# Scan inverse: correction and inverse on opposite partitions, unit diagonal in the factor, both updates evicted as whole matrices, one of them by ScalarE

### Which function is being tuned?

```python
def _wkv7_scan(s0, r, w, k, v, a, b):
    def step(s, inp):
        r_t, w_t, k_t, v_t, a_t, b_t = inp
        sa = jnp.einsum('bhij,bhj->bhi', s, a_t)
        s = (s * w_t[:, :, None, :] + sa[..., None] * b_t[:, :, None, :]
             + v_t[..., None] * k_t[:, :, None, :])
        return s, jnp.einsum('bhij,bhj->bhi', s, r_t)
    ...
    s_final, ys = lax.scan(step, s0.astype(jnp.float32), xs)
    return jnp.swapaxes(ys, 0, 1), s_final
```

### What was edited?

- The correction `Y` and the transposed inverse `TI` move to the opposite partitions of a tile: part 0 and the product `TI` times `Y` go through a new `off_mm`, whose output lies on the other half; `Y` times `TI` stays with `pair_mm`. `TI` has its tiles swapped in pairs (`k ^ 1`), and gets a product of its own from PE in `factors`.
- The unit diagonal is kept in the factor `Mn` (inverted mask `lower`, identity added) and in the level masks, so that both products of part 1 are the new matrices and not increments. DVE copies `TT`; ACT copies `TI` (`inverse_level`). The separate additions `add_ti` and `start_ti` are gone.
- `Mn` is evicted and masked by DVE (before: copied by ACT). In `factors` PE makes `bonus`, `Mn` and `TI` first and the wide products after them.
- The three masked products for the reads move to later levels, after part 0; ACT's scaling of the rows of the chunk before (`y_scale`) is cut in two around the `TI` copies.

```diff
-            c[:, C_LVL + 64 * (n - 1):C_LVL + 64 * n] = pair
+            c[:, C_LVL + 64 * (n - 1):C_LVL + 64 * n] = pair | (s[:, None] == t)
...
+            def off_mm(o, lhs, rhs):
+                for e in (0, HS):
+                    ins = pe.matmul(o[HS - e:P - e], lhs[e:e + HS], rhs[e:e + HS], start=True, stop=True)
+                return ins
...
 PE, factors
+                pe.wait_ge(sm["rk_ready"], c + 1)
+                ...
+                for i, k in enumerate(pairs(g)):
+                    cross_mm(k, pbanks(g, 2, 3, i, CH), kkb[:, k, tokens(c)], ag[:, k, tokens(c)])
+                for i, k in enumerate(pairs(g)):
+                    ins = cross_mm(k + 1, pbanks(g, 3, 2, i, CH, TI_AT), kkb[:, k, tokens(c)], ag[:, k, tokens(c)])
+                ins.then_inc(mn_made[g], 1)
                 for at, src in ((0, ag), (2 * P, kb)):
...
 PE, level
+                if n > 1 and part == 1:
+                    tis[g] += 1
+                    pe.wait_ge(ti_done[g], tis[g])
                 for i, k in enumerate(pairs(g)):
                     if part == 0:
-                        ins = pair_mm(pbank(g, 2 if n == 1 else 3, i, CH), Mn[:, k, :], TT[:, k, :])
+                        ins = off_mm(pbank(g, 3, i, CH), Mn[:, k, :], TT[:, k, :])
                     else:
-                        ins = pair_mm(pbank(g, 3, i, CH), TI[:, k, :], Y[:, k, :])
+                        ins = off_mm(pbank(g, 3, i, CH), TI[:, k ^ 1, :], Y[:, k, :])
                         if not last:
-                            ins = pair_mm(pbank(g, 2, i, CH), Y[:, k, :], TI[:, k, :])
+                            ins = pair_mm(pbank(g, 2, i ^ 1, CH), Y[:, k, :], TI[:, k ^ 1, :])
...
 ACT
+            def inverse_level():
+                skip(1)
+                for g in range(2):
+                    turn(g)
+                    f(TI[:, 4 * g:4 * g + 4, :], bk(g, 2, 4, CH), ACT.Copy).then_inc(ti_done[g], 1)
...
 DVE, factors
+                dve.wait_ge(sm["bonus_ready"], 2 * c + g + 1)
+                seq(v.tensor_tensor(by_parity(Mn[:, k, :]), split_view(g, 2, 3, CH), lower..., ALU.mult))
+                seq(v.tensor_tensor(by_parity(TI[:, k, :]), split_view(g, 2, 3, CH, TI_AT), mask2(C_LOW1), ALU.mult))
                 turn(g)
                 seq(v.tensor_tensor(by_parity(TT[:, k, :]), split_view(g, 0, 1, P)[:, :, :, 0:CH], mask2(C_BD + 2 * CH), ALU.mult))
                 after()
-                fin(g, v.tensor_tensor(TT[:, k, :], TT[:, k, :], eye4, ALU.add))
-            def start_ti(g, c):
...
+                fin(g, v.tensor_tensor(MT[:, :, k, :], MT[:, :, k, :], eye4.unsqueeze(1).to_broadcast([P, 2, 4, CH]), ALU.add))
+                seq(v.tensor_tensor(TI[:, k, :], TI[:, k, :], eye4, ALU.add))
...
 DVE, level
                 else:
-                    fin(g, v.tensor_tensor(TT[:, k, :], TT[:, k, :], bk(g, 3, 4, CH), ALU.add))
-            def add_ti(g):
-                seq(v.tensor_tensor(TI[:, k, :], TI[:, k, :], bk(g, 2, 4, CH), ALU.add))
+                    fin(g, v.tensor_copy(TT[:, k, :], bk(g, 3, 4, CH)))
```

More of the change, by code:

```diff
@@ L294, in build @@
         MbTr, S, Rm, Vt, Bt, Ktk, SA = [small(A_H + KT * P + KT * CH * n, CH) for n in range(7)]
+        MT = arena[:, A_RING:A_RING + 2 * KT * CH].rearrange("p (v k n) -> p v k n", v=2, n=CH)
         Mn, TT, TI, Y, RT, YP = [small(A_RING + KT * CH * n, CH) for n in range(6)]
@@ L299, in build @@
         YT, Z1, Zt, VB = [tmp[:, n, 0:KT * CH].rearrange("p (k n) -> p k n", n=CH) for n in range(4)]
+        lower = hg[:, 0, SEQ:SEQ + CH]
         RK, Wt = [hg[:, n, 0:KT * CH].rearrange("p (k n) -> p k n", n=CH) for n in range(2)]
@@ L343, in build @@
         ev_done = [sem(f"ev_done{g}") for g in range(2)]
-        mn_ready = [sem(f"mn_ready{g}") for g in range(2)]
+        mn_made = [sem(f"mn_made{g}") for g in range(2)]
+        ti_done = [sem(f"ti_done{g}") for g in range(2)]
+        mr_ready = [sem(f"mr_ready{g}") for g in range(2)]
         y_read = [sem(f"y_read{g}") for g in range(2)]
@@ L362, in turned_at @@
         def turned_at(k):
-            return 2048 * (k // 4) + 512 * (k % 2) + CH * (k % 4 // 2)
+            return 2048 * (k // 4) + 512 * (k % 2) + P * (k % 4 // 2)
+        TI_AT = 2 * P + CH
         def by_parity(a):
@@ L831, in _ @@
             ev = [0, 0]
+            tis = [0, 0]
             def step(g, ins):
@@ L859, in factors @@
                     pe.wait_ge(y_read[g], c)
+                pe.wait_ge(sm["rk_ready"], c + 1)
+                for i, k in enumerate(pairs(g)):
+                    cross_mm(k, pbanks(g, 2, 3, i, 1, 2 * P), RK[:, k, :], pcol("rwkv_r_k", k))
+                for i, k in enumerate(pairs(g)):
+                    cross_mm(k, pbanks(g, 2, 3, i, CH), kkb[:, k, tokens(c)], ag[:, k, tokens(c)])
+                for i, k in enumerate(pairs(g)):
+                    ins = cross_mm(k + 1, pbanks(g, 3, 2, i, CH, TI_AT), kkb[:, k, tokens(c)], ag[:, k, tokens(c)])
+                ins.then_inc(mn_made[g], 1)
                 for at, src in ((0, ag), (2 * P, kb)):
@@ L862, in factors @@
                         o = pbanks(g, 0, 1, i, P, at).rearrange("p (v t) -> p v t", v=2)
[L863 to L868, removed]
+                        ins = cross_mm(k, o, src[:, k, tokens(c)], AR[:, k, :, tokens(c)])
                 step(g, ins)
@@ L879, in turn_back, with level @@
                 ins.then_inc(sm["zt_turned"], 1)
-            def level(g, c, n, last, part):
+            def level(g, n, last, part):
                 turn(g)
-                if n == 1 and part == 0:
-                    pe.wait_ge(mn_ready[g], c + 1)
+                if n > 1 and part == 1:
+                    tis[g] += 1
+                    pe.wait_ge(ti_done[g], tis[g])
                 for i, k in enumerate(pairs(g)):
                     if part == 0:
-                        ins = pair_mm(pbank(g, 2 if n == 1 else 3, i, CH), Mn[:, k, :], TT[:, k, :])
+                        ins = off_mm(pbank(g, 3, i, CH), Mn[:, k, :], TT[:, k, :])
                     else:
-                        ins = pair_mm(pbank(g, 3, i, CH), TI[:, k, :], Y[:, k, :])
+                        ins = off_mm(pbank(g, 3, i, CH), TI[:, k ^ 1, :], Y[:, k, :])
                         if not last:
-                            ins = pair_mm(pbank(g, 2, i, CH), Y[:, k, :], TI[:, k, :])
+                            ins = pair_mm(pbank(g, 2, i ^ 1, CH), Y[:, k, :], TI[:, k ^ 1, :])
                 step(g, ins)
@@ L897, in inverse @@
                         for g in range(2):
-                            level(g, c, n, n == levels - 1, part)
+                            level(g, n, n == levels - 1, part)
                     if n == 4 and c:
+                        for g in range(2):
+                            pe.wait_ge(mr_ready[g], c + 1)
                         turn_back(c - 1, turned_at)
@@ L1430, in _, with y_square @@
             f(Wt, ps[:, 0:KT * CH].rearrange("p (k n) -> p k n", n=CH), ACT.Copy).then_inc(sm["wt_ready"], 1)
-            def y_scale(c):
+            def y_square(c):
                 act.wait_ge(sm["yc_ready"], c + 1)
@@ L1439, in y_scale @@
                 f(y_std, y_std, ACT.Sqrt, scale=1.0 / HS, bias=con[:, C_EPS + 2:C_EPS + 3]).then_inc(sm["ystd_ready"], 1)
-                act.wait_ge(sm["yr_ready"], c + 1)
-                for k in range(KT):
+            def y_scale(c, k0, k1):
+                if k0 == 0:
+                    act.wait_ge(sm["yr_ready"], c + 1)
+                for k in range(k0, k1):
                     ins = f(YT[:, k, :], YT[:, k, :], ACT.Copy, scale=y_std[:, k:k + 1])
-                ins.then_inc(sm["yn_ready"], 1)
+                if k1 == KT:
+                    ins.then_inc(sm["yn_ready"], 1)
+            def inverse_level():
+                skip(1)
+                for g in range(2):
+                    turn(g)
+                    f(TI[:, 4 * g:4 * g + 4, :], bk(g, 2, 4, CH), ACT.Copy).then_inc(ti_done[g], 1)
             def z_bias(c, o):
@@ L1476, in _ @@
                 for g in range(2):
-                    turn(g)
+                    act.wait_ge(mn_made[g], c + 1)
                     k = slice(4 * g, 4 * g + 4)
                     f(by_parity(bonus[:, k].unsqueeze(2)), split_view(g, 2, 3, 1, 2 * P), ACT.Copy).then_inc(sm["bonus_ready"], 1)
-                    f(by_parity(Mn[:, k, :]), split_view(g, 2, 3, CH), ACT.Copy).then_inc(mn_ready[g], 1)
+                skip(1)
                 if c:
-                    y_scale(c - 1)
+                    y_square(c - 1)
+                inverse_level()
+                if c:
+                    y_scale(c - 1, 0, 4)
                 if c == NCH:
+                    y_scale(c - 1, 4, KT)
                     break
+                inverse_level()
+                if c:
+                    y_scale(c - 1, 4, KT)
+                for n in range(3, len(LEVELS) - 1):
+                    inverse_level()
                 if c:
                     z_bias(c - 1, turned_at)
```

(48 more changed lines are left out.)

### What does the profiler show before the change?

How to read it: one execution, slowest core, us unless ns; L and a number is a source line. 1 busy time by engine, 2 the same in 40 slices (tenths; PEclk the granted TensorE clock), 3 DMA queues, 4 the chain that set the end, 5 groups by cost and what they waited for, 6 DMA issues and landing times.

```text
span 1806.2 us, 44645 instructions
## 1 busy us (share of the span) xinstructions
PE 1688.4 (93%) x19121; PEld 1560.4 (86%) x19121; DVE 1115.5 (62%) x1759; ACT 664.7 (37%) x1130; POOL 641.9 (36%) x557
## 2 busy tenths in 40 slices
PE   7999888888988899999999989999789999999998
PEld 5888877887876889999999977774689999999998
DVE  7777635756654188737266267998418864636635
ACT  3466223233234345434243232012544543424323
POOL 0112501211233555545454343011055545545433
PEclk9999999999988999999999989999899999999999
DMA  5511300000004312232322232221021223232222
GB/s 186 132 36 59 117 3 16 16 4 15 16 17 108 91 43 86 82 94 73 91 83 70 76 94 59 70 76 42 25 59 48 83 89 90 75 96 80 72 66 80
DMA packets 229139, 122.67 MB, mean 68 GB/s; under 512 B 26369, under 2 KB 226521, under 8 KB 228569
## 3 DMA queue, kind: packets, MB, share of 16 engines
q1 hardware_dynamic: 227579, 119.73, 23.2%
q10 hardware_dynamic: 1390, 0.44, 0.1%
HBM read 111.84 MB, written 9.03 MB: 67 GB/s over the span
## 4 chain that ended last, share of the span: by engine, by line
PE 81%; DVE 12%; ACT 3%; issue 2%; DMA 1%; SPq 0%; ACTq 0%; POOL 0%; DVEq 0%
PE ps L1046 47%; PE ps L685 8%; PE ps L583 7%; PE ps L790 6%; PE ps L797 4%; PE ps L673 4%; PE ps L1203 1%; DVE arena L2014 1%; DVE x L1788 1%; DVE arena L2016 1%; PE ps L1213 1%; DVE hsplit L1792 1%; DVE tmp L1760 1%; DVE arena L2020 1%; DMA arena<-x_sample 1%
## 5 line engine op out<-in xcount | busy, mean ns | idle before, releaser
L1046 PE MATMUL ps<-hsplit,wsplit 128*128 128x288 f32 x4608 | 625.2, 298 | 29.4 <-DVE hsplit L1792 21.5
L1046 PEld LDWEIGHTS ps<-hsplit,wsplit 128*128 128x128 f32 x4608 | 622.5, 191 | 31.2 <-issue 23.3
L2407 POOL TENSOR_TENSOR wsplit<-arena,wsplit 128x1024 fp32r<-128x1024 f32 (+2 forms) x152 | 334.1, 2201 | 350.3 <-ACT wsplit L1542 349.9
L1046 PE MATMUL ps<-hidsplit,wsplit 128*128 128x288 f32 x2112 | 284.6, 296 | 1.8 <-DVE hidsplit L2223 1.8
L1046 PEld LDWEIGHTS ps<-hidsplit,wsplit 128*128 128x128 f32 x2112 | 282.2, 189 | 2.3 <-DVE hidsplit L2223 2.2
L1542 ACT ACTIVATE wsplit<-arena 128x1024 fp32r<-128x1024 f32 (+2 forms) x152 | 143.4, 944 | 270.6 <-PE ps L1046 257.4
L790 PE MATMUL ps<-arena 64*64 64x64 f32 (+1 forms) x5088 | 186.0, 225 | 22.4 <-DVE arena L2014 12.0
L790 PEld LDWEIGHTS ps<-arena 64*64 64x64 f32 x5088 | 168.1, 140 | 36.7 <-DVE arena L2014 17.7
L2208 DVE SCALAR_TENSOR_TENSOR arena<-arena,par 128x512 f32<-128x512 f32 x176 | 153.8, 874 | 18.7 <-ACT arena L1648 6.9
L2395 POOL TENSOR_TENSOR ring_lo<-arena,ring_hi 128x1024 fp32r<-128x1024 f32 x22 | 56.6, 2578 | 200.4 <-ACT ring_hi L1329 200.4
L685 PE MATMUL ps<-hidsplit,ring_hi 128*128 128x288 f32 x560 | 114.6, 306 | 10.4 <-ACT ost L1535 3.9
(11 more groups left out here) (260 smaller groups left out, 2297.0 us busy)
## 6 DMA issues: line engine op xcount, KB each, us to landing
arena<-ffn_w_in SPq DMA_DIRECT2D x88, 512.0 KB, 3.9
arena<-ffn_w_out SPq DMA_DIRECT2D x48, 384.0 KB, 3.1
arena<-conv_w_in SPq DMA_DIRECT2D x16, 512.0 KB, 4.1
arena<-rwkv_wk SPq DMA_DIRECT2D x8, 512.0 KB, 8.1
arena<-rwkv_wr SPq DMA_DIRECT2D x8, 512.0 KB, 3.7
arena<-rwkv_wv SPq DMA_DIRECT2D x8, 512.0 KB, 3.7
arena<-rwkv_wo SPq DMA_DIRECT2D x8, 512.0 KB, 4.3
arena<-ffn_w_out SPq DMA_DIRECT2D x16, 256.0 KB, 2.8
```

Source lines behind the costliest of these rows:

```text
L1046: ins = pe.matmul(ps[:, s + 512 * z:s + 512 * z + HALF], lhs(u, i), rhs[v][:, j, HALF * z:HALF * z + HALF], start=i == 0 and n == 0, stop= ...
L2407: p.tensor_tensor(wsplit[:, at % 4, 1, 0:nf], ring[:, at % 2, 0:nf], wsplit[:, at % 4, 0, 0:nf].bitcast(F32), ALU.subtract)\
```

### How long did it take before?

| | before |
|---|---|
| median of 3 runs | 1810.47 us (1806.7 to 1814.07) |
| the profiled execution's own time | 1808.04 us |
| its span in the profile | 1806.2 us |
| PE busy | 1688.4 us (93%) |
| DVE busy | 1115.5 us (62%) |
| ACT busy | 664.7 us (37%) |
| chain that ended last | PE 81%, DVE 12%, ACT 3%, issue 2% |
| the scan's pair products (line 790) | 252.1 to 538.2 us |

### Did it help?

Faster: a run takes 0.87% less time than it did.

The kernel after the change took 1793.81 us (median of 6 runs, 1789.66 to 1797.38) against 1808.59 us for the kernel before (6 runs, 1805.69 to 1814.07). The ratio is 0.9913, 95% interval 0.9891 to 0.9934: faster by 14.8 us.

The account below looks back on a forecast made before the run. PE and DVE in turn were taken to bound each chunk's inverse. Per chunk -2.0 - 1.5 + 0.9 gave about -2.6 us, about 21 us over eight chunks: 1790 us, range 1782 to 1801.

Parts of the forecast that it names:

- Levels: Inverse of each chunk: three middle levels save 0.65 us each (-2.0), first level falls from 4.2 to about 2.7 (-1.5).
- Start of a chunk: Before the levels: one more PE product and a double-width DVE addition, partly hidden, make it about 0.9 us later.
- The decode chunk: The decode chunk's scan, outside the eight prompt chunks: claimed to gain nearly nothing.
- The way in which the time might have ended on the other side: Part 1 of levels: opposite-half products don't overlap, PE keeps 3.1 us per level, longer start stays: about 1812 us.
- DVE's eight operations per level: Middle level before the change: eight DVE operations of about 0.42 us, some 3.4 us; six after, 2.5 us.

### Why was the prediction right, and where it fell short?

The main cause of the 14.8 us is that part 1 of each level (one of the five steps that build a chunk's inverse), the two products that make the new inverse and the new transposed inverse, takes half the time on PE. These products used two quarters of the array and now alternate over all four: 32 weight loads in 0.56 us, before 1.01. The Trainium skill, "TensorEngine Tiling (Array Packing)", section Key Properties, says that different tiles of the array can load weights and multiply in parallel; the 32 ns and 17 ns per load agree. Before the change a middle level took 3.3 us, with 3.1 us of weight loads on PE and eight operations of DVE without a pause; the placement took PE's load away, and whole-matrix copies with one of them on ScalarE took two of the eight operations from DVE. The five levels of a chunk's inverse fell from 17.14 to 13.75 us.

With the products put back on their own partitions, and nothing else, the kernel took 1803.95 us, ratio 0.9972 to the kernel before, and PE was nearly full again (2.88 of 3.08 us in a middle level). With the copy put back on DVE alone it took 1797.02 us, ratio 0.9931. With both put back it took 1817.61 us, ratio 1.0045, slower than before: without the two, the longer start and the order in which DVE then made its copies were left, and which of these cost how much was not tested apart. So the placement is the larger part and gives most of the gain by itself (1.0045 to 0.9931); ScalarE's copy adds about a sixth of a per cent, within the measurement's uncertainty, once the placement is there.

Point by point:

- Levels: forecast -3.5 us per chunk (-2.0 in the three middle levels, -1.5 in the first), measured -3.39. That the sum fits is luck: the middle levels gave only -1.12 (0.35, 0.37 and 0.40), the first -1.93, and the last, which had little to lose by the forecast, -0.34. A middle level had taken 3.30 us and not 3.4 and came to 2.95 and not 2.75, and the fourth level was no such case at all: its timeline shows six operations of DVE before the change and six after.
- Start of a chunk: forecast +0.9 us for a further product and a double-width addition, measured +0.70 (7.15 to 7.85), of which 0.16 are PE's waits for instructions.
- The products after the inverse: not in the sum, taken as unchanged. They went from 7.39 to 7.87 us, +0.48 per chunk, nearly 4 us in eight. This is the first term that was missing. It goes with PE's waits for its own instructions, which the profile names issue: in this stretch they rose from 0.09 to 0.53 us per chunk, and without them it took 7.30 to 7.42 us in all seven traces. The change adds 64 instructions of PE to each chunk (7,599 to 7,854 matmuls and 7,595 to 7,849 weight loads over eight), all ahead of this stretch, and its faster levels give PE less time in which its supply can catch up. With the same instructions but slower levels (placement and copy both put back, levels 16.62 us) the stretch took 7.60 us, 0.30 of it such waits, so both seem to count. That such instructions cost time was tested by adding products in PE's idle time: about 2 us of PE work per chunk was free as 32 instructions (1793.25 us, ratio 0.9915) and cost about 10 us as 128 (1804.61 us, ratio 0.9968). The change without its 64 instructions was not run.
- The decode chunk: forecast nearly nothing, measured +1.3 us in one execution of each (13.3 to 14.6), since it has two levels to gain on and the whole longer start to pay.
- Together: forecast -2.6 us per chunk and -21, measured -2.20 and -17.6, then +1.3. The profiled executions differ by 13.9 us, some 2.4 us less than these sum to. The stretch behind the eighth chunk took between 1303.6 and 1309.6 us in the seven traces, most of it layers that no kernel here changes, so these 2.4 us are not explained further. The forecast of 1790 us was a gain of 20.5 us on the 1810.47 us known then; the measured 14.8 is 28% less, and 1793.81 us lies inside the range.

The way in which the time might have ended on the other side, products on opposite halves that do not overlap, did not come about. Its price was also too high: with the products back on their own partitions the kernel still took 1803.95 us (0.9972) and not 1812, because its levels, with less work for DVE, took 15.14 us and not 17.14.

One more reading was refuted. DVE's eight operations per level were taken as eight times 0.42 us, 3.4 us. The level before the change had already run in 3.3, and with the copy back on DVE they took 3.09 us without a pause, since an operation that need not wait for the last starts 0.33 us after it. That is why DVE could take the copy back at so low a price.

### What carries over to other kernels?

When two engines in a loop are both nearly full, ease the one whose work can be halved by placement first, and price the other's relief from what is left, not from its own sum: here the two gains were 1.14% and 0.73% alone and 1.32% together, counted from the kernel with both put back. fp32 products of 64 by 64 gained here from alternating over all four quarters of the array, which meant carrying some operands on the opposite partitions. In a stretch of many small products count PE's instructions as well as its busy time: 64 more per chunk came with the change, and waits named issue that each end some 2.5 us after an instruction load began told that the supply was the limit.

### What did the runs show of the hardware that was not expected?

- PE's instructions came in loads of 16384 bytes, 257 instructions each by the counts, 3.6 us apart in the dense stretch, and PE went on 2.3 to 2.75 us after a load began. A weight load and a matmul in some 17 ns, as where all four quarters take turns, use them up faster than that (257 instructions in 2.2 us, worked out from the two). About equal PE work in 96 fewer instructions per chunk was about 10 us faster.
- An fp32 product stands in the trace as two weight loads and two matmuls.
- Operations of DVE on 128x256 fp32 that last 0.42 us start 0.33 to 0.35 us apart when nothing holds them.
